# Two transformer blocks with product-key experts: the last norm's factor moved behind the key scores, the residual turned unscaled, head 0's queries block by block

### What is the reference?

```python
def second_block(x, mem, ...):
    ...
    mixed = jnp.concatenate([sb_o, hg_o, mem_o], axis=-1)
    x = x + mixed @ w_out[l]                       # "out2" in the kernel: 1024 x 1024
    x = x + peer_ffn(rms_norm_2(x, norm_ffn_gain[l]), peer_w_query[l], peer_sub_keys[l],
                     peer_u[l], peer_v[l])
    return x

def rms_norm_2(x, gain):
    y = xf * lax.rsqrt(jnp.mean(xf * xf, axis=-1, keepdims=True) + EPS)
    return (y * gain.astype(jnp.float32)).astype(x.dtype)

def peer_ffn(h, w_query, sub_keys, expert_u, expert_v):   # 8 heads, 128 + 128 keys, 16384 experts
    def block(x_blk):
        q = (x_blk @ w_query).reshape(b, t, PEER_HEADS, 2, HALF_KEY)
        scores = jnp.einsum('bthcd,hcnd->bthcn', q, sub_keys).astype(jnp.float32)
        top_s, top_i = lax.top_k(scores, PEER_TOPK)                        # 16
        cand_s = top_s[..., 0, :, None] + top_s[..., 1, None, :]
        cand_i = top_i[..., 0, :, None] * N_KEYS + top_i[..., 1, None, :]
        ...
        best_s, pos = lax.top_k(cand_s, PEER_TOPK)
        expert_idx = jnp.take_along_axis(cand_i, pos, axis=-1)
        gate = jax.nn.softmax(best_s, axis=-1)
        u = expert_u[expert_idx]
        v = expert_v[expert_idx]
        act = jax.nn.gelu(jnp.einsum('btd,bthkd->bthk', x_blk, u).astype(jnp.float32), approximate=False)
        return jnp.einsum('bthk,bthkd->btd', (gate * act).astype(v.dtype), v)
```

### What was edited?

The transposes take the residual `x` itself and no longer the scaled rows. The norm's factor, which is one positive number per token and so leaves the order of the scores alone, is applied in the softmax of the gates (`scale=` and `gate_args`) and in the rows for the dot products (`gained_rows`, after the unit's expert numbers). Column group 0 of `out2` is added to `x` before group 1 is done. Group 1 is computed for both token blocks in its first half, then for block 0, whose transposes, queries and scores come before or between block 1's remaining parts. Block 1 of group 1 gets its residual by a matmul with the identity, and ACT copies it. Head 0's queries and scores are done per token block in PSUM groups of their own.

```diff
@@ -292,6 +289,8 @@
          ("ca", 5), ("sbo", 1), 4, ("ssq", 0), ("ssq", 1), ("ca", 6), 5, ("ca", 7), 6, 7, ("ssq", 2)]
 H3_BANK = (5, 6, 7, 2)
 OUT2_BANK = {(0, 0): 2, (0, 1): 3, (1, 0): 5, (1, 1): 4}
+UNIT0_GROUPS = ((("h4T", 0, 0), 0), (("wq", 0, 0), 6), (("h4T", 0, 1), 1), (("h4T", 0, 2), 7), (("h4T", 1, 0), 0),
+                (("keys", 0, 0), 7), (("h4T", 1, 1), 1), (("wq", 0, 1), 3), (("keys", 0, 1), 2))
 TAIL2_BANK = {("memO",): 2, ("hgx",): 4, ("hgo",): 5, ("sbo", 0): 1, ("sbo", 1): 6,
               ("ssq", 0): 7, ("ssq", 1): 4, ("ssq", 2): 7}
...
@@ -1385,9 +1386,10 @@
             stick_values(6)
             stick_values(7)
             head_sums(2)
-            for n in range(2):
-                project_rows("out2", "out2", n)
+            project_rows("out2", "out2", 0)
             acc = {(tb, c): banks[4 + 2 * tb + c] for tb in range(TB) for c in range(2)}
+            keysT = keep.rearrange("p (c n) -> p c n", c=16)
+
             def seed(tb):
 
                 for c in range(2):
@@ -1396,8 +1398,44 @@
                     nc.tensor.matmul(acc[tb, c][:, :], ident[:, :], x[:, tb, c * 512:(c + 1) * 512],
                                      start=True, stop=False, skip_group_check=True)
 
-            rows_to_features("h4T", tmp, 4)
-            keysT = keep.rearrange("p (c n) -> p c n", c=16)
+            def out2_late(ps, half, r, tb):
+
+                k = 4 * half + r
+                return three_parts(ps[:, :], (hT_hi[:, k, tokens(tb)], hT_lo[:, k, tokens(tb)]),
+                                   (d_hi[:, r, :], v_lo[:, r, :]), k == 0, k == KD - 1)
+
+            def turn_rows(name, tb, ks):
+
+                ps = begin(name)
+                for kk, k in enumerate(ks):
+                    last = nc.tensor.transpose(ps[:, kk * P:(kk + 1) * P], x[:, tb, k * P:(k + 1) * P], ident[:, :])
+                end(last, name)
+
+            def first_queries(tb, ks):
+
+                name = ("wq", 0, tb)
+                w = ring[:, QUERY_SLOT[0], :].rearrange("p (k n) -> p k n", k=KD)
+                if ks[0] == 0:
+                    begin(name)
+                    pe.wait_ge(s_wq[0], 16)
+                ps = banks[PLAN[name][0]]
+                for k in ks:
+                    for c in range(2):
+                        last = nc.tensor.matmul(ps[:, c * P:(c + 1) * P], w[:, k, c * P:(c + 1) * P],
+                                                hT[:, k, tokens(tb)], start=(k == 0 and c == 0),
+                                                stop=(k == KD - 1), skip_group_check=True)
+                if ks[-1] == KD - 1:
+                    end(last, name)
+
+            def first_scores(tb):
+
+                if tb == 0:
+                    pe.wait_ge(s_keys, 16)
+                wait_read(pe, ("wq", 0, tb))
+                ps = begin(("keys", 0, tb))
+                for c in range(2):
+                    last = mm(ps[:, c * P:(c + 1) * P], pqT[:, c, tokens(tb)], keysT[:, c, :])
+                end(last, ("keys", 0, tb))
 
             def queries(h, part):
 
@@ -1408,8 +1446,6 @@
                     pe.wait_ge(s_wq[h % 2], 16 * (h // 2 + 1))
                 ps = banks[PLAN[name][0]]
                 for k in (2 * part, 2 * part + 1):
-                    if h == 0 and k % 2 == 0:
-                        wait_read(pe, ("h4T", k // 2))
                     for c in range(2):
                         last = nc.tensor.matmul(ps[:, c * T:(c + 1) * T], w[:, k, c * P:(c + 1) * P], hT[:, k, :],
                                                 start=(k == 0 and c == 0), stop=(k == KD - 1), skip_group_check=True)
@@ -1419,14 +1455,57 @@
 
             def key_scores(h):
 
-                if h == 0:
-                    pe.wait_ge(s_keys, 16)
                 ps = begin(("keys", h))
                 for tb in range(TB):
                     for c in range(2):
                         at = tb * T + c * P
                         last = mm(ps[:, at:at + P], pqT[:, 2 * (h % 2) + c, tokens(tb)], keysT[:, 2 * h + c, :])
                 end(last, ("keys", h))
+
+            late = [begin(("out2", 1, tb)) for tb in range(TB)]
+            d = DENSE_AT[("out2", 1, 0)]
+            for r in range(4):
+                wait_low(d, r)
+                for tb in range(TB):
+                    last = out2_late(late[tb], 0, r, tb)
+                last.then_inc(s_dused, 1)
+            pe.wait_ge(s_x1v, 1)
+            turn_rows(("h4T", 0, 0), 0, range(4))
+            d = DENSE_AT[("out2", 1, 1)]
+            for r in range(4):
+                wait_low(d, r)
+                last = out2_late(late[0], 1, r, 0)
+            end(last, ("out2", 1, 0))
+            wait_read(pe, ("h4T", 0, 0))
+            first_queries(0, range(4))
+            pe.wait_ge(s_x1v, 3)
+            turn_rows(("h4T", 0, 1), 0, (4, 5))
+            turn_rows(("h4T", 0, 2), 0, (6, 7))
+            out2_late(late[1], 1, 0, 1).then_inc(s_dused, 1)
+            wait_read(pe, ("h4T", 0, 1))
+            first_queries(0, (4, 5))
+            wait_read(pe, ("h4T", 0, 2))
+            first_queries(0, (6, 7))
+            turn_rows(("h4T", 1, 0), 1, range(4))
+            first_scores(0)
+            out2_late(late[1], 1, 1, 1).then_inc(s_dused, 1)
+            out2_late(late[1], 1, 2, 1).then_inc(s_dused, 1)
+            open_mm(late[1][:, :], ident[:, :], x[:, 1, 512:1024])
+            end(out2_late(late[1], 1, 3, 1), ("out2", 1, 1))
+            pe.drain().then_inc(s_dused, 1)
+            wait_read(pe, ("h4T", 1, 0))
+            pe.wait_ge(s_x1s, 1)
+            seed(0)
+            turn_rows(("h4T", 1, 1), 1, range(4, 8))
+            first_queries(1, range(4))
+            wait_read(pe, ("h4T", 1, 1))
+            first_queries(1, range(4, 8))
+            pe.drain().then_inc(s_wqu, 1)
+            first_scores(1)
+            seed(1)
+            for part in range(4):
+                queries(1, part)
+            key_scores(1)
 
             def expert_values(s):
 
@@ -1439,14 +1518,6 @@
                                             skip_group_check=True)
                 last.then_inc(s_vused, 1)
 
-            for h in range(2):
-                for part in range(4):
-                    queries(h, part)
-                key_scores(h)
-                if h == 0:
-                    pe.wait_ge(s_x1, 6)
-                    seed(0)
-                    seed(1)
             for u in range(UNITS):
...
@@ -1883,17 +1954,44 @@
             high_parts(("out2", 0, 1))
             mixed_high(2)
             high_parts(("out2", 1, 1))
-            root(0, x, 2)
-            for q in range(2):
-                ps = wait_full(act, ("h4T", q))
-                for k in (2 * q, 2 * q + 1):
-                    ins = nc.scalar.activation(hT[:, k, :], ps[:, k % 2 * T:(k % 2 + 1) * T], ACT.Copy,
+            def features_scaled(name, tb, ks):
+
+                ps = wait_full(act, name)
+                for kk, k in enumerate(ks):
+                    ins = nc.scalar.activation(hT[:, k, tokens(tb)], ps[:, kk * P:(kk + 1) * P], ACT.Copy,
                                                scale=vcol("ffn2", k))
-                free(ins, ("h4T", q))
+                free(ins, name)
+
+            def first_queries_out(tb):
+
+                ps = wait_full(act, ("wq", 0, tb))
+                free(nc.scalar.copy(pqT[:, 0:2, tokens(tb)], ps[:, 0:T].rearrange("p (c t) -> p c t", c=2)),
+                     ("wq", 0, tb))
+
+            def last_root(tb):
+
+                link(nc.scalar.activation(junk, x[:, tb, :], ACT.Square, accum_out=ssq[:, tb:tb + 1]))
+                row_root(0, tb, eps)
+
+            features_scaled(("h4T", 0, 2), 0, (6, 7))
+            first_queries_out(0)
+            features_scaled(("h4T", 1, 0), 1, range(4))
+            act.wait_ge(s_x1v, 3)
+            last_root(0)
+            ps = wait_full(act, ("out2", 1, 1))
+            ins = nc.scalar.copy(x[:, 1, 512:1024], ps[:, :])
+            free(ins, ("out2", 1, 1))
+            wait_read(act, ("out2", 1, 1))
+            nc.scalar.copy(stat[:, 152:153], one).then_inc(s_x1s, 1)
+            features_scaled(("h4T", 1, 1), 1, range(4, 8))
+            last_root(1)
+            first_queries_out(1)
+
             def gate_exp(u):
 
                 act.wait_ge(s_gexp, u + 1)
                 nc.scalar.activation(best2[:, u, :], best2[:, u, :], ACT.Exp, bias=low_max[:, u:u + 1],
+                                     scale=rstd[:, u % TB:u % TB + 1],
                                      accum_out=gsum[:, u:u + 1]).then_inc(s_gex2, 1)
 
             def queries_out(h):
@@ -1904,6 +2002,7 @@
 
             def row_to_bank(u):
 
+                act.wait_ge(s_rows, min(u, 1) + 1)
                 if u:
                     act.wait_ge(s_dot, u * TOPK)
...
@@ -1928,10 +2027,6 @@
                 act.wait_ge(s_vused, PICKS - (TB - 1 - tb) * TOPK)
                 nc.scalar.copy(x[:, tb, c * 512:(c + 1) * 512], banks[4 + 2 * tb + c][:, :]).then_inc(s_res[tb], 1)
 
```

(77 more changed lines are left out.)

### Where does the old version spend its time?

One profiled execution on the slowest core, in us unless ns is written; L12 is line 12 of the kernel. 1 busy time (PEld: TensorE's weight loads), 2 busy tenths in 40 slices (PEclk: granted clock), 3 DMA queues, 4 the chain that ended last, 5 costly groups with the idle time before them and its releaser, 6 DMA issues.

```text
span 1336.4 us, 14027 instructions
## 1 busy us (share of the span) xinstructions
PE 1149.7 (86%) x4866; PEld 749.8 (56%) x4866; DVE 851.1 (64%) x1811; ACT 477.1 (36%) x1042; POOL 554.9 (42%) x479
## 2 busy tenths in 40 slices
PE   6889898899999999998768797888878888977976
PEld 3667777699888689866633343433434334323332
DVE  6777458544561578565676667766677677677543
ACT  3463133655544565654221222212222123222111
POOL 1457233566776455413243343333333333433420
PEclk8899789999999999999878998988989989889889
DMA  9533333545475443212399999999999999999993
GB/s 383 218 127 126 126 128 143 193 169 189 162 282 206 177 152 127 95 48 95 123 423 422 422 421 422 421 421 421 422 421 422 421 421 421 422 422 422 421 421 135
DMA packets 53463, 381.17 MB, mean 285 GB/s; under 512 B 6160, under 2 KB 6544, under 8 KB 7568
## 3 DMA queue, kind: packets, MB, share of 16 engines
q0 software_dynamic: 36864, 268.45, 48.3%
q1 hardware_dynamic: 15664, 111.00, 22.3%
q10 hardware_dynamic: 864, 0.82, 0.2%
HBM read 379.20 MB, written 1.05 MB: 285 GB/s over the span
## 4 chain that ended last, share of the span: by engine, by line
PE 44%; DMA 34%; DVE 13%; ACT 4%; issue 3%; POOL 1%; PEldq 1%; PEld 0%; SPq 0%; DVEq 0%; POOLq 0%; ACTq 0%
DMA arena<-uv_dram,arena 26%; PE bank L765 15%; PE bank L1436 9%; PE bank L729 7%; PE row_bank L765 6%; DMA ring<-uv_dram,arena 4%; PE row_bank L729 2%; DMA memT<-uv_dram,arena 2%; DMA mix_rows<-uv_dram,arena 2%; DVE gain_rows_in L2805 2%; DVE arena L2218 1%; PE bank L1414 1%; DVE arena L2693 1%; PE bank L852 1%; POOL v_lo L2000 1%
## 5 line engine op out<-in xcount | busy, mean ns | idle before, releaser
L1436 PE MATMUL bank<-arena 128*128 128x512 f32 x684 | 338.6, 647 | 92.9 <-ACT arena L1923 92.4
L2000 POOL TENSOR_TENSOR v_lo<-ring,d_hi 128x512 fp32r<-128x512 f32 x189 | 270.4, 1445 | 281.5 <-ACT d_hi L1537 212.8
L1436 PEld LDWEIGHTS bank<-arena 128*128 128x128 f32 x684 | 138.6, 207 | 277.6 <-issue 164.1
L1990 POOL DMA_INDIRECT arena<-uv_dram,arena x171 | 161.6, 945 | 305.7 <-PE bank L1436 262.8
L1537 ACT CAST d_hi<-ring 128x512 fp32r<-128x512 f32 x200 | 120.9, 620 | 138.8 <-PE bank L765 83.5
L2805 DVE SCALAR_TENSOR_TENSOR gain_rows_in<-arena,row_bank 128x1024 f32<-128x1024 f32 x86 | 104.9, 1220 | 80.9 <-DMA arena<-uv_dram,arena 80.9
L1915 ACT ACTIVATE arena<-arena 128x4 f32<-128x4 f32 x64 | 13.1, 205 | 393.9 <-DVE gain_rows_in L2805 393.9
L2080 DVE TENSOR_TENSOR v_lo<-ring,d_hi 128x512 fp32r<-128x512 f32 x63 | 58.7, 931 | 131.1 <-ACT d_hi L1537 121.6
L2805 DVE SCALAR_TENSOR_TENSOR arena<-arena,row_bank 128x1024 f32<-128x1024 f32 x85 | 103.7, 1220 | 49.2 <-DMA arena<-uv_dram,arena 49.2
L1923 ACT ACTIVATE arena<-ident,arena 128x128 f32<-128x128 f32 x256 | 81.7, 389 | 108.3 <-DVE arena L2812 108.3
L729 PE MATMUL bank<-arena 128*128 128x128 f32 (+5 forms) x456 | 66.9, 296 | 3.8 <-ACT arena L1903 1.4
(11 more groups left out here) (391 smaller groups left out, 2267.3 us busy)
## 6 DMA issues: line engine op xcount, KB each, us to landing
ring<-w_dram SPq DMA_DIRECT2D x93, 1024.0 KB, 4.8
arena<-w_dram SPq DMA_DIRECT2D x9, 1024.0 KB, 11.1
arena<-uv_dram,arena POOLq DMA_INDIRECT x171, 23.4
x<-x_dram SPq DMA_DIRECT2D x1, 1024.0 KB, 5.9
arena<-mem_dram SPq DMA_DIRECT2D x1, 1024.0 KB, 17.6
out_dram<-x SPq DMA_DIRECT2D x2, 512.0 KB, 4.9
arena<-const_dram SPq DMA_DIRECT2D x1, 868.0 KB, 18.1
ring<-uv_dram,arena POOLq DMA_INDIRECT x34, 24.8
```

Source lines behind the costliest of these rows:

```text
L1436: last = nc.tensor.matmul(acc[tb, c][:, :], diag[:, s % N_DIAG, :], expert_rows(s)[:, D + c * 512:D + (c + 1) * 512], start=False, stop=(s ...
L1990: nc.gpsimd.indirect_dma_start(expert_rows(s), None, uv_in, bass.IndirectOffsetOnAxis(ap=ids[:, s:s + 1], axis=0)).then_inc(s_got[s % ROWS ...
L2000: nc.gpsimd.tensor_tensor(v_lo[:, r, :], dense_quarter(d, r), d_hi[:, r, :], ALU.subtract).then_inc(s_dpl, 1)
```

### How fast was the old version?

| | before |
|---|---|
| time, median of 3 runs | 1334.21 us (1334.15 to 1338.16) |
| profiled execution: its time, its span | 1338.2 us, 1336.4 us |
| PE busy, weight loads | 1149.7 us (86%), 749.8 us |
| DVE, ACT, POOL busy | 851.1, 477.1, 554.9 us |
| gathers (software_dynamic queue) | 36,864 packets, 268.45 MB |
| mean granted TensorE clock | 0.934 |

### What was predicted before the run?

The prediction took the end to follow the first gather, with DMA full behind it; 16.4 us gained on the serial chain ahead, less 1 to 3 for slow matmuls and hand-offs, gave 1334.2 - 15 = 1319.2 us, range 1314.5 to 1324.

### Faster or slower?

Change in run time: -0.9%.

The kernel after took 1325.92 us (median of 5 runs, 1325.52 to 1327.78) against 1336.47 us for the kernel before (5 runs, 1334.15 to 1340.01): a ratio of 0.991, 95% interval 0.9893 to 0.9927. By the ratio that is about 12 us less (9.8 to 14.3); the two medians are 10.6 us apart. The forecast was 1319.2 us with 1314.5 to 1324 as its range, so the direction held, and the time came out 6.7 us above the forecast and 1.9 us above the range.

The account below looks back on a forecast made before the run.

Parts of the forecast that it names:

- local sum: From the second out2 group to unit 0's scores: steps added up, scores ready at 632.5 against 648.88, 16.4 us gained, taken as 15.
- Nearly all of the gain reaches the end: From first gather to end: the gathers' slack covers unit 1's later numbers, so nearly all of the 15 us shortens the total.
- 15 row buffers: Buffers for gathered expert rows, 1 MB each, 37 us of transfers at 421 GB/s; claimed to cover unit 1's later numbers.

### Why the prediction's direction held, its local sum came out and its time was too low

**What bounds the kernel: right.** The prediction took the end to follow the first gather, because the DMA engines are full from there on. In all eight profiled executions of this study the last gather is issued 634.1 to 638.5 us after the first, while the first was issued between 643.5 and 660.3 us. The Trainium skill, page "DMA: Bandwidth & Descriptors", section "Where 436 GB/s comes from", puts the ceiling of the 16 ports into SBUF at 435 GB/s, and the windows here, at 421, come near it. The same section gives about 358 GB/s as the limit that binds between HBM and SBUF; the gathers of this kernel, which runs on one core alone, go past it.

**The local sum: right in the trace, partly by luck.** The forecast was that the scores of unit 0 (head 0, token block 0) come 16.4 us earlier relative to the output projection, less 1.4 us for slow matmuls and hand-offs, so that the first gather gains 15. Measured, the stretch from the second group of the output projection to the first gather went from 40.56 to 25.47 us, 15.1 less. Two things met in that number.

The first is the base. 2.6 us of the 15.1 belonged to the one execution before that the forecast's rows came from: its 32 query matmuls took 9.77 us at a granted clock of 0.73, and the same matmuls of the same code took 7.19 us at 1.00 in two other executions. Against those the change gains 12.5 us: 4.0 by the factor moved off the chain, 4.5 by transposes, queries and scores for one token block alone, and 4.0 by putting block 1's last parts of the output projection behind block 0's queries. The first and the last were measured by a kernel with that part alone and by one that lacks it; the 4.5 is what lies between those two.

The second is the sum itself. The chain from block 0's last projection matmul to the scores was added up to 4.7 us, and it took 5.9 (628.51 to 634.45). Two groups of eight query matmuls were priced at 1.1 and 1.2 us, and took 1.78 each. The price of 0.14 us was that of one matmul as the trace lists it, and the trace lists each of the eight as two (x16 in the chain). The scores were put at 0.4 and took 0.70. The 1.4 us set aside for a slow clock, which did not come, covered this. The granted clock was 1.00 between 630 and 640 us, 0.61 before. In the execution before, TensorE had run no matmul for 3.5 us ahead of 633.0; its granted clock was then 0.50 (1.2 GHz) until 642.0 and 0.95 from 642 to 647 us, and matmuls kept it busy for most of that time. The Trainium skill, page "TensorE: Matmul & The Clock Gate", Part 1, says of this gate that "the default state is throttled, and activity releases the throttle", and that the moment of release varies from run to run; the trace agrees on both, since the clock rose while matmuls ran, and in two other executions of the same code it was 1.00 over all 32 query matmuls.

**"Nearly all of the gain reaches the end": this step failed.** The prediction asked only whether the 15 row buffers would run dry. They did not: the DMA engines ran at 420 to 422 GB/s from there to the end of the gathers. Its reason was misread, though. It took the first dot product to start 15.6 us after the first gather (675.14); the trace before has it at 669.3, 9.8 us after. After the change it starts 13.2 us after the first gather, behind VectorE's added rows. It does so too in the kernel after without head 3's load, whose stage behind the first gather is no longer than before, so this delay cost nothing.

What the prediction left out is other traffic in the same engines: 1.05 MB of head 3's query weights. Before, that load was issued 0.3 us ahead of the first gather and moved while the gathers were starting up. After, head 2's load had that place, and head 3's was issued 9.1 us behind the first gather; between 10 and 20 us behind it the gathers moved 3.22 MB instead of 4.23. The stage from the first gather to the end became 2.9 us longer (676.9 to 679.75). With head 3's load left out of the kernel after, the gathers moved 4.25 MB there and the stage took 676.25 us; with it left out of the kernel before, the stage took 676.6. So without this load the two stages are equal within 0.4 us, and the load accounts for the whole of the 2.9. Leaving head 2's load out, which is issued just ahead of the first gather after the change, gave 0.7 us.

The other kernels agree. Where head 3's load left 0.2 to 0.3 us ahead of the first gather, the stage took 676.9 and 677.0 us before the change and 677.4 with the factor alone moved. Where it left 7.8 to 9.1 us behind, the stage took 678.65 us with the output projection put back whole, 679.1 without head 2's load and 679.75 after the change. By its bytes the load is worth 2.5 us (an estimate, 1.05 MB at 421 GB/s); leaving it out gave 3.5, and the last microsecond is not explained.

**The base of the subtraction was too low.** 15 us were taken from 1334.2 us, the median of three runs. Five runs of the kernel before gave 1336.47, 27 later ones 1338.97 (1333.98 to 1342.69), and 13 others 1338.25. The stretch ahead of the change scatters: the second out2 group began between 618.06 and 622.29 us in the eight profiled executions, with the same work ahead of it. From 1336.5 us, the forecast would have read 1321.5. So of the 6.7 us between forecast and measurement 2.3 are the base and 2.9 head 3's load. The remaining 1.5 go by the gain: 12.5 us and not 15 against an execution at full clock would be 2.5, one more than is missing, and that is within the scatter of the runs.

**The main cause of the outcome.** The kernel is 10.6 us (medians) to 12 us (ratio) faster because unit 0's expert numbers, and with them the first gather, come 12.5 us earlier against executions at full clock (15.1 in the two traces), and 2.9 us of it return because head 3's query weights now move while the gathers fill the DMA engines. In the two profiled executions -15.1 + 2.9 + 0.6 (a later start of the changed stretch) = -11.6 us. With 12.5 the sum is -9.7 us, just short of the measured interval of 9.8 to 14.3 us; 1 to 2 us of the measured gain are then left over. A slow clock in the changed stretch of some executions of the kernel before would add to the gain: one of the three traces of that code had it, worth 2.6 us. How often it comes is not shown.

### What carries over to other kernels?

Where a stage is paced by the bytes through the DMA engines, list every transfer issued near its start, not only the stage's own: starting the stage earlier by x us gains x less about the transfer time of each load whose release did not move with it, and which now falls where the engines are full. Here two loads slid: one only into the start-up of the gathers, where the engines had room, the other into the full stretch. When a figure of the sum depends on the granted clock, look for the same instructions at the other level before pricing them (here 9.77 and 7.19 us for the same 32 matmuls), and don't take the difference as won. When a price is read off a trace, check that it counts the same thing as the sum does: here a query matmul of the code was two in the trace. A positive factor per row can be applied behind a ranking of scores; here that took 4.0 us off a serial chain, because squares, root, reciprocal and scaled rows then run beside it.

### What did the runs show of the hardware that was not expected?

- A load of 1 MB costs the gathers very different amounts by where it is issued. Left out, it shortened the stage by 0.7 us where it was issued 0.7 us ahead of the first gather, by 0.2 us at 0.3 us ahead, and by 3.5 us at 9.1 us behind it. Each is one pair of executions, and the two small figures don't differ clearly: by the bytes that the gathers moved in the first 10 us they are 0.08 MB (0.2 us) and 0.44 MB (1.0 us). With no load beside them the gathers had moved 0 and 0.05 MB 2 us after the first gather instruction began, and 0.56 and 0.64 MB after 4 us; in that gap the engines have room.
- With identical instructions ahead, 24 matmuls of the output projection took 5.70 us in one execution (the kernel after), at a granted clock of 1.00, and 7.29 to 7.33 us in the seven others (0.77 in the kernel before), and the changed stretch began up to 4.2 us apart. The kernel before scattered over 9 us in 27 runs.
- The stretch from the second group of the output projection to the first gather repeated closely where the clock was the same: 25.47 us in all three executions with the whole change, and 37.98 and 38.01 us in two of the kernel before.
